# Small fp32 matmuls of a decoder block placed side by side on row and column tiles of TensorE

### What does this kernel compute?

```python
for _ in range(DEPTH):                       # DEPTH = 1, T = 256 tokens, D = 1024, 8 heads of 64
    h = rms_norm(x, norm1_g) * (1 + scale1) + shift1      # shift, scale, gate = silu(c) @ w_ada + b_ada
    proj = h @ w_in                                       # 1024 x 5376
    p_rwkv, q, k, v, g_a, g_b = jnp.split(proj, cuts, axis=-1)
    y_a = rwkv7_mixer(p_rwkv, ...) @ w_branch_a           # a delta-rule scan over tokens, state 64 x 64 per head
    y_b = moba_attention(heads(q), heads(k), heads(v)).reshape(B, T, MOBA_WIDTH) @ w_branch_b
    mixed = (jax.nn.sigmoid(g_a) * y_a + jax.nn.sigmoid(g_b) * y_b) @ w_out
    x = x + gate1 * mixed
    h2 = rms_norm(x, norm2_g) * (1 + scale2) + shift2
    x = x + gate2 * moe_ffn(h2, ...)                      # top 4 of 32 experts, 3 matrices of 1024 x 1024 each
return rms_norm(x, normf_g)
# in rwkv7_mixer:
    w = -jax.nn.softplus(-(w0 + jnp.tanh(xw) @ w2)) - 0.5 # w2, a2: 64 x 512
    a = jax.nn.sigmoid(a0 + xa @ a2)
    def step(S, inp):
        r_t, w_t, k_t, v_t, a_t, b_t = inp
        sa = jnp.einsum('bhij,bhj->bhi', S, a_t)
        S = S * w_t[:, :, None, :] + sa[..., None] * b_t[:, :, None, :] + v_t[..., None] * k_t[:, :, None, :]
        return S, jnp.einsum('bhij,bhj->bhi', S, r_t)
```

### What does the change do?

Matmuls that contract 64 rows no longer use zeros: the two heads of a pair (or the two LoRA products) are contracted on array rows 0 to 63 and 64 to 127, in two instructions that stand next to each other and write different PSUM banks. The operand of one head is then 64 rows by 256 columns where it was 128 by 512 for the pair. Outputs of 64 array columns are issued in alternation between the two halves of the columns, and `modulate` goes round all four groups of 32 columns at each step, so it now waits for both of its units at its start. The sums over heads become 64 by 64 blocks. The zero fills of four operands on GpSimd and the split copy of q on ScalarE go away.

```diff
--- before.py
+++ after.py
@@ -201,7 +201,6 @@
         w2, a2, g2 = WG[:, 0:512], TMP[:, 512:1024], WG[:, 512:1024]
         Btok, Ktok = WG[:, 0:512], WG[:, 512:1024]
         YB = QK[:, 0:4, :]
-        Qz = (QK[:, 0:4, :], GAB[:, 8:12, :])
         gate1b = QK_t[:, 1024:2048]
         scale2b, shift2b = VM_t[:, :], WG[:, :]
         modrest = modrow[:, 512:1536].rearrange("p (v n) -> p v n", v=4)
@@ -418,10 +417,6 @@
                                          pattern=[[-1, P]], channel_multiplier=1))
...
             link(nc.gpsimd.memset(ones, 1.0))
-            link(nc.gpsimd.memset(QK_t[64:128, 0:1024], 0.0))
-            link(nc.gpsimd.memset(GAB_t[0:64, 2048:3072], 0.0))
-            link(nc.gpsimd.memset(WG[64:128, 0:512], 0.0))
-            link(nc.gpsimd.memset(a2[0:64], 0.0))
             link(nc.gpsimd.memset(same, 1.0))
...
                     if kind in ("r", "k", "v", "lora"):
                         dst, f = PR[:, j, 1:257], ACT.Copy
-                    elif kind == "q":
-                        nc.scalar.activation(Qz[0][0:64, j, :], src[0:64], ACT.Copy)
-                        src, dst, f = src[64:128], Qz[1][64:128, j, :], ACT.Copy
-                    elif kind == "km":
+                    elif kind in ("q", "km"):
                         dst, f = QK[:, j, :], ACT.Copy
...
                     dve.wait_ge(sem["bk_full"], u + 1)
                     V.tensor_tensor(BK[:, 2 * q:2 * q + 2].rearrange("p i j a t -> p i j (a t)"),
-                                    PS[:, 0:2, :].rearrange("p j (i t) -> p i j t", i=2),
+                                    PS[:, 0:2, :].rearrange("p i (j t) -> p i j t", j=2),
                                     maskU_t[:, :].unsqueeze(1).unsqueeze(1).broadcast_to([P, 2, 2, T]), ALU.mult).then_inc(sem["bk_read"], 1)
...
             def modulate(n, bank, c0, part=(0, KC)):
 
-                for step in range(2 * part[0], 2 * part[1]):
-                    i, k = step // KC, step % KC
-                    if k == 0:
-                        full(n + i)
-                    w = unit(n + i).rearrange("p (k n) -> p k n", k=KC)
-                    for g in (2 * i, 2 * i + 1):
+                if part[0] == 0:
+                    full(n)
+                    full(n + 1)
+                for k in range(*part):
+                    for g in range(4):
+                        w = unit(n + g // 2).rearrange("p (k n) -> p k n", k=KC)
                         last = M.matmul(PS[32 * g:32 * g + 32, bank, c0:c0 + T], scr[:, k, :], w[:, k, T * (g % 2):T * (g % 2) + T],
                                         start=(k == 0), stop=(k == KC - 1), tile_position=(0, 32 * g))
                 return last
...
+            def head_sums(banks, x):
+
+                for step in range(2):
+                    for r in range(2):
+                        rows, b = slice(64 * r, 64 * r + 64), (step + r) % 2
+                        last = M.matmul(banks[rows, 512 * b:512 * b + 512], blk[rows, rows], x(rows, b), start=True, stop=True)
+                return last
+
...
             pe.wait_ge(sem["lora_loaded"], 48)
             pe.wait_ge(sem["lora_act"], 1)
-            pe.wait_ge(sem["zeros_ready"], 1)
-            for name, w in (("zw", w2), ("za", a2)):
-                ps, done = begin(name)
-                for q in range(HP):
-                    last = M.matmul(ps[:, T * q:T * q + T], w[:, P * q:P * q + P], PR[:, 12, 1:257], start=True, stop=True)
-                last.then_inc(done, 1)
+            zw, zw_done = begin("zw")
+            za, za_done = begin("za")
+            for q in range(HP):
+                at = slice(T * q, T * q + T)
+                last_w = M.matmul(zw[:, at], w2[0:64, P * q:P * q + P], PR[0:64, 12, 1:257], start=True, stop=True)
+                last_a = M.matmul(za[:, at], a2[64:128, P * q:P * q + P], PR[64:128, 12, 1:257], start=True, stop=True)
+            last_w.then_inc(zw_done, 1)
+            last_a.then_inc(za_done, 1)
...
             pe.wait_ge(sem["kk_sq"], 1)
-            for h in range(2):
-                last = M.matmul(ps[:, 512 * h:512 * h + 512], blk, SQf[:, 512 * h:512 * h + 512], start=True, stop=True)
-            last.then_inc(done, 1)
+            head_sums(ps, lambda rows, b: SQf[rows, 512 * b:512 * b + 512]).then_inc(done, 1)
...
             pe.wait_ge(sem["tile_read"], reads(tile_at("km", 7) + 1))
             ps, done = begin("s0")
             for h in range(RH):
-                last = M.matmul(ps[:, P * place(h):P * place(h) + P], Qz[h % 2][:, h // 2, 0:P], QK[:, 4 + h // 2, 0:P], start=True, stop=True)
+                r = slice(64 * (h % 2), 64 * (h % 2) + 64)
+                last = M.matmul(ps[:, P * place(h):P * place(h) + P], QK[r, h // 2, 0:P], QK[r, 4 + h // 2, 0:P], start=True, stop=True)
             last.then_inc(done, 1)
             for name, h0 in (("s1a", 0), ("s1b", 4)):
                 ps, done = begin(name)
                 for h in range(h0, h0 + 4):
                     c0 = 512 * (h % 2) + T * ((h - h0) // 2)
-                    last = M.matmul(ps[:, c0:c0 + T], Qz[h % 2][:, h // 2, P:T], QK[:, 4 + h // 2, :], start=True, stop=True)
+                    r = slice(64 * (h % 2), 64 * (h % 2) + 64)
+                    last = M.matmul(ps[:, c0:c0 + T], QK[r, h // 2, P:T], QK[r, 4 + h // 2, :], start=True, stop=True)
                 last.then_inc(done, 1)
             run(AFTER_K, AFTER_V)
 
...
             ps, done = begin("bonus")
             pe.wait_ge(sem["bon_ready"], 1)
-            for q in range(HP):
-                last = M.matmul(ps[:, T * q:T * q + T], blk, PR[:, q, 1:257], start=True, stop=True)
-            last.then_inc(done, 1)
+            head_sums(ps, lambda rows, b: PR[rows, 2 * b:2 * b + 2, 1:257]).then_inc(done, 1)
...
             ps, done = begin("pv")
             pe.wait_ge(sem["auxa_free"], AUX.index("pt2") // 2 + 1)
             pe.wait_ge(sem["tile_read"], reads(AFTER_V))
-            for h in range(RH):
-                r = slice(64 * (h % 2), 64 * (h % 2) + 64)
-                c0 = T * (h // 2)
-                v = slice(HD * h, HD * h + HD)
-                M.matmul(ps[r, c0:c0 + P], VM[:, 0, v], PT[:, 0, place(h), :], start=True, stop=True)
-                M.matmul(ps[r, c0 + P:c0 + T], VM[:, 0, v], PT[:, 1, place(h), :], start=True, stop=False)
-                last = M.matmul(ps[r, c0 + P:c0 + T], VM[:, 1, v], PT[:, 2, place(h), :], start=False, stop=True)
+            for q in range(HP):
+                for b in range(3):
+                    for i in range(2):
+                        h, c0 = 2 * q + i, T * q + P * (b > 0)
+                        last = M.matmul(ps[64 * i:64 * i + 64, c0:c0 + P], VM[:, b // 2, HD * h:HD * h + HD], PT[:, b, place(h), :],
+                                        start=(b < 2), stop=(b != 1))
             last.then_inc(done, 1)
...
                         pe.wait_ge(sem["bk_read"], u)
                     for j, src in enumerate((B4, K4)):
-                        last = M.matmul(PS[:, j, :], src[:, q, c, :], ARz[:, q].rearrange("p i a t -> p (i a t)"), start=True, stop=True)
+                        for i in range(2):
+                            r = slice(64 * i, 64 * i + 64)
+                            last = M.matmul(PS[:, i, T * j:T * j + T], src[r, q, c, :], ARz[r, q, i].rearrange("p a t -> p (a t)"), start=True, stop=True)
                     last.then_inc(sem["bk_full"], 1)
                     if u:
                         pe.wait_ge(sem["x_read"], u)
                     for i in range(2):
-                        last = M.matmul(PS[:, 2 + i, 0:P], ARz[:, q, i, 0, :], B4[:, q, c, :], start=True, stop=True)
+                        r = slice(64 * i, 64 * i + 64)
+                        last = M.matmul(PS[:, 2 + i, 0:P], ARz[r, q, i, 0, :], B4[r, q, c, :], start=True, stop=True)
                     last.then_inc(sem["x_full"], 1)
                     if q < 3:
...
                 pe.wait_ge(sem["u_read"], c + 1)
-                for h in range(RH):
-                    v = slice(HD * h, HD * h + HD)
-                    r = slice(64 * (h % 2), 64 * (h % 2) + 64)
-                    o = PS[r, 2, P * (h // 2):P * (h // 2) + P]
-                    M.matmul(o, Us[:, v], BK[:, h, 0, 1, :], start=True, stop=False)
-                    last = M.matmul(o, VT[:, c, v], BK[:, h, 1, 1, :], start=False, stop=(c == 0))
-                    if c:
-                        last = M.matmul(o, S1[:, h // 2, :], ARz[:, h // 2, h % 2, 1, :], start=False, stop=True)
+                for q in range(HP):
+                    for part in range(2 + c):
+                        for i in range(2):
+                            h = 2 * q + i
+                            v = slice(HD * h, HD * h + HD)
+                            x, w = ((Us[:, v], BK[:, h, 0, 1, :]), (VT[:, c, v], BK[:, h, 1, 1, :]), (S1[:, q, :], ARz[:, q, i, 1, :]))[part]
```

(20 more changed lines are left out.)

### Where does the old version spend its time?

One profiled execution on the slowest core, in us unless ns is written; L12 is line 12 of the kernel. 1 busy time (PEld: TensorE's weight loads), 2 busy tenths in 40 slices (PEclk: granted clock), 3 DMA queues, 4 the chain that ended last, 5 costly groups with the idle time before them and its releaser, 6 DMA issues.

```text
span 1411.6 us, 17706 instructions
## 1 busy us (share of the span) xinstructions
PE 1280.1 (91%) x7687; PEld 723.0 (51%) x7687; DVE 353.8 (25%) x616; ACT 141.2 (10%) x241; POOL 70.5 (5%) x113
## 2 busy tenths in 40 slices
PE   5999999999989999988989898897899998989886
PEld 3887779797554444433434343344344443434432
DVE  2273345455542112111111111111112111111113
ACT  0241300000120000000000000000000000000001
POOL 6000120101300000000000000000000000000000
PEclk9999999999999999999999999998999999999999
DMA  9933613408589999999999999996799999999994
GB/s 342 296 120 119 232 67 120 179 2 317 193 331 395 409 409 410 409 409 409 409 409 409 408 409 409 409 409 248 303 409 409 409 409 409 409 408 409 409 409 165
DMA packets 130812, 467.30 MB, mean 331 GB/s; under 512 B 4198, under 2 KB 6048, under 8 KB 130724
## 3 DMA queue, kind: packets, MB, share of 16 engines
q1 hardware_dynamic: 129444, 461.82, 83.7%
q0 software_dynamic: 1280, 4.21, 0.9%
HBM read 464.96 MB, written 1.06 MB: 330 GB/s over the span
## 4 chain that ended last, share of the span: by engine, by line
PE 65%; DMA 26%; DVE 3%; SPq 2%; ACT 2%; issue 1%; DVEq 0%; POOL 0%
PE PS L1416 22%; DMA ring<-in_exp_w_up 21%; PE PS L1432 10%; PE PS L1134 10%; DMA ring<-in_exp_w_gate 4%; PE PS L1392 4%; PE PS L1270 3%; PE PS L1079 2%; PE PS L1399 2%; PE PS L1339 2%; PE PS L1260 1%; SPq L366 1%; PE PS L1424 1%; PE PS L1241 1%; ACT GAB_t L648 1%; PE PS L1326 1%
## 5 line engine op out<-in xcount | busy, mean ns | idle before, releaser
L1416 PE MATMUL PS<-ring,GAB_t 128*64 128x256 f32 (+1 forms) x3072 | 486.2, 468 | 68.3 <-DMA ring<-in_exp_w_gate 41.4
L1416 PEld LDWEIGHTS PS<-ring,GAB_t 128*64 128x64 f32 x3072 | 222.7, 140 | 312.1 <-issue 161.7
L1432 PE MATMUL PS<-ring,PR_t 128*64 128x512 f32 x1056 | 239.3, 594 | 18.8 <-ACT PR_t L655 18.1
L1432 PEld LDWEIGHTS PS<-ring,PR_t 128*64 128x64 f32 x1056 | 78.1, 136 | 137.3 <-issue 131.6
L1134 PE MATMUL PS<-hT_t,ring 128*128 128x256 f32 x608 | 136.1, 380 | 0.6 <-DVE hT_t L736 0.6
L1134 PEld LDWEIGHTS PS<-hT_t,ring 128*128 128x128 f32 x608 | 113.7, 190 | 16.4 <-issue 1.1
L999 DVE TENSOR_SCALAR PR_t<-PS 128x512 f32<-128x512 f32 x32 | 22.1, 692 | 336.0 <-PE PS L1418 336.0
L1005 DVE TENSOR_SCALAR PR_t<-PS 128x256 f32<-128x256 f32 x64 | 27.2, 425 | 224.2 <-PE PS L1418 224.2
L977 DVE TENSOR_TENSOR PR_t<-PS,GAB_t 64x512 f32<-64x512 f32 x32 | 21.9, 684 | 213.5 <-PE PS L1432 213.5
L1399 PE MATMUL PS<-PR_t,VM_t 128*128 128x512 f32 x136 | 62.9, 605 | 1.5 <-DVE PR_t L978 1.5
L655 ACT ACTIVATE PR_t<-PS 128x256 f32<-128x256 f32 x64 | 24.5, 383 | 385.0 <-PE PS L1424 385.0
(11 more groups left out here) (312 smaller groups left out, 851.6 us busy)
## 6 DMA issues: line engine op xcount, KB each, us to landing
ring<-in_exp_w_down SPq DMA_DIRECT2D x64, 2048.0 KB, 23.9
ring<-in_exp_w_gate SPq DMA_DIRECT2D x32, 4096.0 KB, 28.9
ring<-in_exp_w_up SPq DMA_DIRECT2D x32, 4096.0 KB, 30.9
ring<-in_w_ada SPq DMA_DIRECT2D x12, 2048.0 KB, 8.1
ring<-in_w_in SPq DMA_DIRECT2D x10, 2048.0 KB, 12.3
ring<-in_w_out SPq DMA_DIRECT2D x2, 2048.0 KB, 12.3
ring<-in_w_branch_b SPq DMA_DIRECT2D x1, 2048.0 KB, 13.8
ring<-in_w_branch_a SPq DMA_DIRECT2D x1, 2048.0 KB, 7.7
```

What stands on the lines that cost most here:

```text
L1416: last = M.matmul(o, x[:, s, :], quarters(w[:, s, :])[:, js, h, :], start=(s == 0), stop=False, tile_position=(0, 64 * h))
L1432: last = M.matmul(PS[64 * h:64 * h + 64, 3, :], hidT[:, q, 64 * f:64 * f + 64], w[:, 4 * (q // 2) + 2 * f + q % 2, 512 * h:512 * h + 512], ...
```

### How long did it take before?

| | |
|---|---|
| time, median of 3 runs | 1413.63 us (1412.87 to 1413.88) |
| profiled execution, its time | 1413.46 us |
| its span in the profile | 1411.6 us |
| PE busy / DVE / ACT / POOL | 1280.1 us (91%) / 353.8 (25%) / 141.2 (10%) / 70.5 (5%) |
| mean granted TensorE clock | 0.973 |
| HBM read | 464.96 MB |

### Did it help?

The kernel now needs 1.4% less time.

| | before | after |
|---|---|---|
| time, median | 1413.25 us (4 runs) | 1392.22 us (4 runs, 1391.27 to 1394.31) |
| ratio after / before | | 0.9863, 95% interval 0.9849 to 0.9877 |
| profiled execution: time, span | 1413.46, 1411.6 us | 1391.44, 1389.7 us |
| PE busy | 1280.1 us | 1252.7 us |
| DVE / ACT / POOL busy | 353.8 / 141.2 / 70.5 us | 352.1 / 139.6 / 66.2 us |

The account below looks back on a forecast made before the run. TensorE was taken to bound the kernel where the change acts. Savings of 3.5 + 1.7 (LoRA) + 3 + 8.6 + 6.7 + 3.1 + 1.5 = 28.1 us, less 3, gave 1388.5 us, range 1382 to 1399.

Parts of the forecast that it names:

- tiles run side by side, and four groups halve two: Modulation: two alternating column groups already took 109 ns against 216 for full-array LoRA products; four should halve this once more.
- the modulation of 7.0 us: Time taken for each of six modulations before the change; the first waits for weights, the other five lie on the path.
- four modulations: The second, the one after the scores and two inside the chunks: 3.5 us each, before deductions for waits.
- the last: The last modulation on the path was to save 3.1 us.
- The two inside the chunks: Two modulations inside the chunks: 3.5 us each, less 0.3 for a wait, so 6.7 us saved.
- a wait on VectorE's read: Modulations inside the chunks: 0.3 us taken off their saving for waiting on VectorE's 1.22 us read.
- the second modulation, in the prologue: The modulation following the one that waits for its weights was to save 3.5 us.
- scores and softmax: Scores save 2.6 us, the modulation after them 3.5; VectorE's chain shortens only about 1.4, so about 3 of 6.1 stay.
- changes of shape: Changes of tile shape may cost some tenths each and four groups may not scale fully: 3 us taken off the sum.
- the 4.3 us that were forecast: Per chunk: four B/K products of 1.72 us halve, four small ones behind lose about 0.22 each; 8.6 in all.
- alternating the 64-column outputs: Issuing the 64-column outputs in alternation was to save perhaps 1.5 us in all.
- the head sums: The sums over heads were to save nothing.

### Why was the prediction right, and which of its steps missed?

**The main cause.** TensorE set the pace of the first half, and the change shortened its queue there by letting small matmuls run on different parts of the array at once; the experts, bound by their weights at 409 GB/s, simply start earlier. About half of the gain is the modulation with four groups of columns: put back to two groups the kernel took 0.9932 of the time of before instead of 0.9863, and the new modulation alone in the kernel before gave 0.9923. The other half is mostly the products of 64 rows: 1.72 to 1.06 us for each of eight B/K pairs, 3.45 to 1.93 us for LoRA, 5.24 to 3.55 us for the scores. The lighter work of the other engines gave nothing: with the zero fills and the split copy put back the kernel took 0.9856 of the time of before. The forecast (faster, 1388.5 us, range 1382 to 1399) had the direction, the mechanism and the range; its sum of 28.1 us, 25.1 after an allowance, was too large for the measured 21. By the chains 19.6 us were gained up to the gather ahead of the experts, where the sum had 28.1. The other 2.3 of the 21.9 us between the two profiled spans came behind it, where nothing was forecast, and 1.6 of these go with the granted clock (last paragraph of this section): that part of the agreement is luck.

**Right: tiles run side by side, and four groups halve two.** A whole modulation of 64 instructions went from 6.20 to 3.59 us, half of one from 3.58 to 1.86. At 3.59 / 64 = 0.056 us an instruction this is 3.8 times the pace of the full-array LoRA instructions (3.45 / 16 = 0.216 us, also 256 columns). The Trainium skill, "TensorE: Matmul & The Clock Gate", section "Measured speedup vs the span model", has 3.07 times for four tiles placed by rows; the four column groups in this trace do better than that.

**Wrong size: the modulation of 7.0 us.** That number came from the second modulation, and half of it, 3.5 us, was booked for four modulations, 3.1 for the last. But that one began at 28.59 us, at a granted clock of 0.50 from 26 to 30 us, the lower of its two levels (1.2 GHz). At full clock a whole one took 6.20 us, less than two halves of 3.58. The reading of this is that where one half follows the other all four groups already overlapped: in the second chunk of before, 24 instructions inside a half took 2.71 us, 24 across the boundary 1.88. So the last one saved 2.6 us, not 3.1. The two inside the chunks were put at 6.7 us, after 0.3 off for a wait on VectorE's read, and saved 5.8: 3.4 in the first chunk, as two halves at full clock, and 2.4 in the second (its B/K products and the modulation between them, up to the inverse, took 14.82 us with the old modulation put back, 12.43 with the new). The wait on VectorE's read came to about 0.1 us, an estimate from the third B/K period of that chunk (2.39 us, where 1.06 + 0.22 + 0.98 would do).

**Wrong: the second modulation, in the prologue, would save 3.5 us.** It saved 0.75 at most: the first tile began at 38.19 us instead of 38.94. What the modulation now meets is the landing of its fourth unit of weights, in either order. In the kernel after it waits for that until 29.87 us; with the modulation put back to two groups its second half waited until 30.41, and the first tile began at 37.36 us, earlier still; with the new modulation alone in the kernel before it waited until 29.44, and the first tile began at 38.48. Only the kernel before shows no such wait: at a granted clock of 0.50 up to 30 us it came to that unit late. In the profiled execution of the kernel after, TensorE was idle ahead of it, the clock fell, and it took 5.04 us; with the zero fills and the split copy put back it took 3.69, at full clock. This was the largest miss, 2.75 us, and the trace of before could have shown it: its DMA share was 0.99 over the first 38 us.

**Right within half a microsecond: scores and softmax.** Of 6.1 us saved there, 3 were forecast to remain, because TensorE would run into the end of the softmax. 2.5 remained (from the scores to the tile behind the attention transposes, 1.73 us ahead became 4.24). The scores kept 1.7 of their 2.6: TensorE now waits 0.5 us for VectorE, which still reads the first scores out of the bank. The modulation behind them kept about 1.1; then TensorE waits for VectorE's last division. From the start of the scores to that division it is 35.6 us (163.67 - 128.06) where it was 36.8 (166.56 - 129.79): 1.2 us shorter, 1.4 were forecast. The reason is another than the one given, that VectorE reads the scores in order: the exponential stands on ScalarE behind three copies of projection tiles, and so moves with TensorE.

**Right size, for the stated reason: changes of shape.** 3 us were taken off for changes of shape and imperfect scaling. Scaling was nearly perfect; the changes of shape cost about 2.5 us, an estimate summed from the chains: 1.5 and 0.4 in the chunks, 0.4 around LoRA, 0.2 behind the scores. In a kernel with 80 extra small products between projection steps, those on half rows cost 33 us more than those on full rows, 0.20 us at each change. In the kernel after this reads as 1.06 us for B/K products that would need 0.86, tiles of 1.49 instead of 1.30 us behind them, 7.10 instead of 6.91 behind LoRA. In the first chunk it took 1.5 of the 4.3 us that were forecast. In the second chunk the filler is a modulation, so the shape changed before too, and 3.9 us of 4.3 came (18.69 us became 12.43, less the 2.4 of the modulation). The Trainium skill, "TensorEngine Tiling (Array Packing)", section "Key Properties", says that changing the tiling mode drains TensorE; the traces agree that a change costs time, and put the price at 0.20 us.

**Wrong: 1.5 us for alternating the 64-column outputs.** About 0.6 us came, by the chains; this part was not run alone. In the profile of before, 48 such instructions of 128 columns took 3.04 us, 0.063 us each, where full-array ones take 0.112: two heads already overlapped although two or three matmuls of one head stood in a row. When the 64-row matmuls of LoRA, the scores and the B/K products were grouped by halves, four instructions a side cost nothing (1.07 against 1.06 us), eight a side cost 0.97 us.

**Wrong: the head sums** were forecast at nothing and cost 0.34 us around the norm of the keys and 0.30 us around the group norm: the same columns stream through in blocks of 64 by 64, with changes of shape around them (1.86 instead of 1.72 us, and 0.2 on the tiles behind).

**Not settled:** 1.6 of the 21.9 us between the two profiled spans come from the gather ahead of the first experts, at a granted clock of 0.79 in one and 1.00 in the other. It does not go with one part of the change: the gather took 5.21 us with the modulation alone, and 3.59 in three variants of the kernel after, but 4.84 and 5.22 in the two variants of it with added small products. What sets it stays open.

### What carries over to other kernels?

Where TensorE's queue is full, small products pay in proportion to how many parts of the array they keep busy; a zero-padded operand hides a factor of two. Count the changes of array shape, 0.20 us each here, and give a short product its own shape only if it wins more than the 0.4 us of the round trip, or stands next to work of the same shape. Take durations from a stretch with the clock and the weights of the place where the change acts.

### What did the runs show of the hardware?

- A change between full rows and half rows cost 0.20 us each way. Going back from column groups to full rows cost 0.19 us; that already stood in the profile of before: projection tiles behind a modulation took 3.65 us where others took 3.46.
- fp32 matmuls on the two halves of the rows, each with 128 columns of weights, run fully at once: two instructions of 256 columns started every 0.21 us.
- Matmuls on different halves of the rows can start out of program order: one started ahead of three that stood before it in the queue. Neighbours therefore need not alternate strictly; four instructions a side overlapped as well as pairs in alternation (1.07 and 1.06 us).
- A VectorE instruction on 128x2 elements took 0.17 us with GpSimd idle, and 1.92 us while GpSimd multiplied a mask of 128x896 elements beside it (2.94 us, where that took 2.08 us in the kernel after).
